# A weight split in two parts, a projection cut around a norm's transposes, one copy moved ahead of an exponential, and squares summed on VectorE

## The chip, the cores and the metric

The kernel runs on one core of one Trainium2 chip. The metric is device time in microseconds for one launch, the median of several runs. Engines are named as in the profile: PE is TensorE, DVE is VectorE, ACT is ScalarE, POOL is GpSimd, SP is SyncE, which here only issues DMAs.

## What is computed

One decoder layer on 256 tokens of width 1024 in float32, and a final norm. Cut to what matters here:

```python
h    = rmsnorm(x, ln_mix_g)
proj = h @ w_in                                   # lru_x | lru_gate | q | k | v
mixed = concat(rmsnorm(rg_lru(...) * gelu(gate)), rmsnorm(moba_attention(q, k, v)))
x = x + mixed @ w_out
xn, memn = rmsnorm(x, ln_cross_g), rmsnorm(mem, ln_mem_g)
q, k, v = xn @ w_cq, memn @ w_ck, memn @ w_cv     # 4 heads of width 256, 256 memory tokens
x = x + (softmax(q @ k.T / 16) @ v) @ w_co
x = x + peer_ffn(rmsnorm(x, ln_ffn_g))            # 128*128 experts, 8 heads, top 16 of each
out = rmsnorm(x, ln_final_g)
```

## The kernel before

Every large product is done with operands split in two fp32r parts, high and low, and three matmuls for each product (high by high, high by low, low by high).

**Projections.** The weights of all projections are cut into 38 units of 256 columns (`UNITS`). A unit's 1 MB arrives in one of four slots of `wraw`. ACT copies it into the high half of `wsp` (`w_high`, line 495), DVE subtracts that from the original for the low half (`w_low`, line 856; for the two units in `POOL_LOW` it is POOL, line 449), and PE runs 48 matmuls (`unit`, line 1349). There are two slots of `wsp`, so the halves of unit u+2 can be made once unit u is done. Unit 0 alone is split in two halves of four 128-row chunks each, to start early. PE waits for the low half of a unit through `wsplit`.

**Norms.** For a norm, DVE or ACT scales the rows into `xs` (semaphore `s_xs`, one count for each 128 tokens), PE transposes them into four PSUM banks (`transposes`, line 1319, 8 for each half of the tokens), ACT takes the high part out with the gain (`t_high`, line 532), and DVE the low part (`t_low`, line 880). The unit that follows is started with `fresh`, and so waits for each chunk of `t_low`. Around the second norm (`ln_cross`) stands unit 21, `U_CV3`, the last quarter of the memory's values: its operand is `memt`, which the norm does not touch. `after_norm` has ACT copy the first half of the weight of unit 23 (line 682, which waits until unit 21 is done), then `t_high`, then the second half (line 684).

**Cross attention.** For each head h, PE makes scores, DVE takes the maximum (lines 1063, 1065), ACT the exponential (`cross_exp`, line 615), DVE divides (line 959), PE transposes the probabilities (line 1455), ACT copies them to `ptr` (`probs_t`, line 625), PE multiplies by the values (`cross_pv`, line 1467), and ACT and DVE take the result out in two parts (`cross_out`, line 697; `cross_low`, line 1070). All engines work through lists written by hand, in order; DVE's there reads `cross_max(3)`, the low half of unit 27, `cross_low(2)`, `cross_low(3)`.

**Experts.** Routing writes gates into a map in HBM with 192 indirect DMAs of POOL (line 462); blocks of it come back as `wblk`. Meanwhile PE goes over the 128 key rows of `peer_u`, with 512 KB for each from HBM; then over those of `peer_v` (lines 1603, 1604), whose operand needs the map.

**The end.** The last two key rows are done chunk by chunk: for each of the eight chunks of 128 channels PE runs six matmuls (`v_chunk`, line 1614); DVE, which has by then put the residual on the sparse part (line 1298), adds the chunk (line 1302); ACT squares it into `ysq` (line 834) and multiplies by the gain (line 835); PE sums the squares over the partitions with a product by ones (`square_sum`, line 1620), two chunks behind. Then ACT takes a root (837), DVE a reciprocal (1304), PE broadcasts it (1660), DVE multiplies the eight chunks (1308), and SP and ACT send them out.

Of the kernel before, what the change touches and what calls it, by code (L numbers as in the profile page):

```python
# [82 lines left out]
WIDE0 = 80  # L83
ROUTE0 = 95


def build(nc, x, mem, par, wa, wx, w, keys_t, u_t, v, wmap, adump, sgate, sidx, xres, out):
    ctx = ExitStack()
    with ctx:
# [132 lines left out]
        s_ad, s_ws, s_fma, s_al = (sem(n) for n in ("s_act_dumped", "s_sparse_weights", "s_sparse_fma", "s_al_sums"))  # L222
        s_rtr, s_xe, s_xa = sem("s_residual_transposed"), sem("s_residual_taken"), sem("s_residual_added")
        s_us = sem("s_u_halves_added")
# [265 lines left out]
        def _(act):  # L490
# [74 lines left out]
            w_high(1)  # L565
# [112 lines left out]
            def after_norm(u, k, gain):  # L678

                act.wait_ge(s_wr[(u + 2) % WRAW], 16 * ((u + 2) // WRAW + 1))  # L680
# [30 lines left out]
            cross_out(1)  # L711
            cross_exp(3)
            probs_t(HEADS + 2, 2 * T)
# [118 lines left out]
            for c in range(DC):  # L832
                act.wait_ge(s_ya, c + 1)
                nc.scalar.activation(ysq[:, c], fin[:, c], ACT.Square).then_inc(s_fs, 1)
                nc.scalar.activation(fin[:, c], fin[:, c], ACT.Copy, scale=pcol("ln_final", c)).then_inc(s_fg, 1)
            act.wait_ge(s_ss, 1)
            nc.scalar.activation(fin_dev, acc[:, 0, 0:TT], ACT.Sqrt, bias=tcol[:, 3:4], scale=1.0 / D).then_inc(s_fd, 1)
            for c in range(1, DC, 2):
                act.wait_ge(s_fin, c + 1)
                act.dma_start(out[P * c:P * c + P, :], fin[:, c]).then_inc(s_outa, 16)  # L840
# [3 lines left out]
        def _(dve):  # L844
# [57 lines left out]
            w_low(1)  # L902
# [393 lines left out]
            for c in range(DC):  # L1296
                dve.wait_ge(s_ysp, c + 1)
                V.tensor_tensor(fin[:, c], fin[:, c], xr2[:, c], ALU.add).then_inc(s_xa, 1)
            for c in range(DC):
                dve.wait_ge(s_xa, c + 1)  # L1300
                dve.wait_ge(s_yc, c + 1)
                V.tensor_tensor(fin[:, c, NS:T], vbank(c)[:, 0:DT], fin[:, c, NS:T], ALU.add).then_inc(s_ya, 1)
            dve.wait_ge(s_fd, 1)
            V.reciprocal(fin_rec, fin_dev).then_inc(s_frc, 1)
            dve.wait_ge(s_fb, 1)
            dve.wait_ge(s_fg, DC)
            for c in range(DC):
                V.tensor_tensor(fin[:, c], fin[:, c], acc[:, 1, 0:T], ALU.mult).then_inc(s_fin, 1)
# [3 lines left out]
        def _(pe):  # L1312
# [10 lines left out]
            def unit(u, xin, fresh=None, part=(0, DC)):  # L1323


                if u == 0:
                    pe.wait_ge(s_w0l, 1)
                elif part[0] == 0:
# [63 lines left out]
            unit(1, xt)  # L1392
# [43 lines left out]
            unit(U_CV3, memt)  # L1436
            transposes(2, xs)

# [211 lines left out]
            for c in range(DC):  # L1650
# [3 lines left out]
                if c >= 2:  # L1654
# [45 lines left out]
```

## Time and profile before

| | us |
|---|---|
| median of 3 runs | 980.06 (979.57 to 982.13) |
| the profiled execution's own time | 980.02 |
| its span, first to last instruction | 978.2 |
| PE busy | 965.0 (99%) |
| DVE busy | 789.3 (81%) |
| ACT busy | 549.8 (56%) |
| POOL busy | 487.7 (50%) |
| mean granted TensorE clock | 0.997 |

The profiled execution's time is the span and 1.82 us around it. Times in the rows further down are microseconds from the start of the span; a duration behind a start is that of the instruction or of a merged run of them, and square brackets say how long the engine had been idle and what ended that.

### The profile page before, as it was taken

The numbers are of one execution on the slowest core, as the hardware profiler recorded it, in microseconds if no ns is written. First come the engines' busy times: TensorE is split into PE (matmuls) and PEld (weight loads), VectorE is DVE, ScalarE is ACT, GpSimd is POOL, SyncE is SP. The second block draws the span as 40 slices with busy tenths as digits, with TensorE's granted clock in tenths as the row PEclk, the third lists the DMA queues.
The fourth block names the chain that finished last, engine by engine and source line by source line (L and its number), as shares of the span: only waits on it lengthen the run. The fifth ranks groups of instructions, "written<-read, shape, count | busy, mean of one in ns | idle before, by whom it ended". The sixth has DMA issues, their size and how long they took to land.

```text
span 978.2 us, 18476 instructions
## 1 busy us (share of the span) xinstructions
PE 965.0 (99%) x7043; PEld 933.4 (95%) x7043; DVE 789.3 (81%) x1543; ACT 549.8 (56%) x979; POOL 487.7 (50%) x315
## 2 busy tenths in 40 slices
PE   8999999999999999999999999999999999999997
PEld 8999899999999999999998888889999999999997
DVE  5758666455999999999988787777899998989894
ACT  6776555545555646455464565546555555555554
POOL 1000001001388888888788888827388863323200
PEclk9999999999999999999999999999999999999998
DMA  9689764524637687878878877869999999999981
GB/s 319 211 295 339 246 228 152 204 87 133 212 55 206 169 212 181 212 171 202 204 197 203 192 174 195 201 195 317 324 356 354 358 361 365 344 353 365 392 287 44
DMA packets 134683, 235.12 MB, mean 240 GB/s; under 512 B 38656, under 2 KB 88576, under 8 KB 134240
## 3 DMA queue, kind: packets, MB, share of 16 engines
q1 hardware_dynamic: 97680, 208.14, 63.1%
q0 software_dynamic: 36224, 25.70, 14.1%
q8 instruction: 29, 0.48, 0.2%
q10 hardware_dynamic: 720, 0.57, 0.2%
q14 instruction: 30, 0.25, 0.1%
HBM read 216.38 MB, written 17.97 MB: 240 GB/s over the span
## 4 chain that ended last, share of the span: by engine, by line
PE 54%; POOL 32%; issue 7%; DVE 3%; DMA 2%; ACT 2%; DVEq 0%; POOLq 0%; ACTq 0%
POOL wmap L462 32%; PE acc L1349 18%; PE acc L1603 11%; PE bank L1603 10%; PE bank L1604 5%; PE acc L1604 5%; DMA wmap<-gate,widx 1%; DVE wsp L856 1%; PE bank L1467 1%; PE bank L1445 1%; PE bank L1378 0%; DMA wblk<-wmap 0%; ACT xt L532 0%; DMA xr<-x 0%; ACT wsp L495 0%
## 5 line engine op out<-in xcount | busy, mean ns | idle before, releaser
L462 POOL DMA_INDIRECT wmap<-gate,widx x192 | 322.3, 1679 | 90.9 <-issue 59.7
L738 ACT ACTIVATE hl<-raw 128x1024 fp32r<-128x1024 f32 x192 | 202.7, 1058 | 82.5 <-PE bank L1569 41.6
L1092 DVE TENSOR_TENSOR hl<-raw,hl 128x1024 fp32r<-128x1024 f32 x99 | 121.0, 1223 | 26.2 <-ACT hl L738 25.9
L1536 PE MATMUL bank<-xt,hl 128*128 128x256 f32 x480 | 135.9, 283 | 0.0
L1537 PE MATMUL bank<-xt,hl 128*128 128x256 f32 x480 | 135.8, 283 | 0.0
L1538 PE MATMUL bank<-xt,hl 128*128 128x256 f32 x480 | 135.7, 283 | 0.0
L485 POOL DMA_INDIRECT vg<-v,idx_v x48 | 74.1, 1544 | 118.8 <-DVE acc_s L1233 98.8
L1099 DVE TENSOR_TENSOR hl<-raw,hl 128x512 fp32r<-128x512 f32 x186 | 119.5, 688 | 17.0 <-ACT hl L738 15.7
L1603 PE MATMUL bank<-whl,hl 128*128 128x416 f32 x380 | 121.0, 368 | 0.7 <-DVE acc L1241 0.7
L1603 PE MATMUL acc<-whl,hl 128*128 128x416 f32 x380 | 121.5, 370 | 0.0
L1349 PE MATMUL acc<-xt,wsp 128*128 128x256 f32 x960 | 119.6, 285 | 1.6 <-DVE xt L880 0.9
L1349 PEld LDWEIGHTS acc<-xt,wsp 128*128 128x128 f32 x960 | 116.6, 191 | 2.7 <-issue 1.5
L856 DVE TENSOR_TENSOR wsp<-wraw,wsp 128x2048 fp32r<-128x2048 f32 x35 | 80.2, 2291 | 47.6 <-ACT wsp L495 47.2
L1568 PE MATMUL bank<-xt,hl 128*128 128x512 f32 x288 | 102.4, 399 | 0.0
L1604 PE MATMUL bank<-whl,hl 128*128 128x208 f32 x380 | 98.0, 258 | 0.0
L1604 PE MATMUL acc<-whl,hl 128*128 128x208 f32 x380 | 97.9, 258 | 0.0
L495 ACT ACTIVATE wsp<-wraw 128x2048 fp32r<-128x2048 f32 x35 | 66.9, 1913 | 53.7 <-PE acc L1349 53.7
L1537 PEld LDWEIGHTS bank<-xt,hl 128*128 128x128 f32 x480 | 92.0, 192 | 0.0
L1538 PEld LDWEIGHTS bank<-xt,hl 128*128 128x128 f32 x480 | 92.0, 192 | 0.0
L1536 PEld LDWEIGHTS bank<-xt,hl 128*128 128x128 f32 x480 | 91.9, 191 | 0.0
L476 POOL DMA_INDIRECT aw_s<-adump,idx_a x48 | 72.3, 1507 | 26.4 <-issue 14.3
L748 ACT ACTIVATE act_w<-bank 128x208 f32<-128x208 f32 x80 | 27.6, 345 | 97.1 <-PE bank L1538 96.7
(284 smaller groups left out, 2253.4 us busy)
## 6 DMA issues: line engine op xcount, KB each, us to landing
raw<-u_t SPq DMA_DIRECT2D x128, 512.0 KB, 4.5
raw<-v SPq DMA_DIRECT2D x128, 512.0 KB, 5.8
wmap<-zeros SPq DMA_DIRECT2D x6, 2048.0 KB, 11.7
wblk<-wmap SPq DMA_DIRECT2D x62, 192.0 KB, 6.0
wraw<-w_in SPq DMA_DIRECT2D x9, 1024.0 KB, 9.3
wraw<-w_pq SPq DMA_DIRECT2D x8, 1024.0 KB, 5.2
wraw<-w_ck SPq DMA_DIRECT2D x4, 1024.0 KB, 8.0
wraw<-w_cv SPq DMA_DIRECT2D x4, 1024.0 KB, 7.7
```

Of the source, the lines that this page charges most:

```text
L462: nc.gpsimd.indirect_dma_start(out=wmap, out_offset=bass.IndirectOffsetOnAxis(ap=set_ranks(widx, k)[:, h, r:r + 1], axis=0), in_=set_ranks ...
L738: nc.scalar.activation(eslot(k, 0, second), raw[:, k // 2, k % 2], ACT.Copy).then_inc(ready, 1)
L856: V.tensor_tensor(wsp[:, u % 2, 1], wraw[:, u % WRAW], wsp[:, u % 2, 0].bitcast(F32), ALU.subtract).then_inc(s_wl, 1)
L1092: V.tensor_tensor(eslot(k, 1, second), raw[:, k // 2, k % 2], eslot(k, 0, second).bitcast(F32), ALU.subtract).then_inc(ready, 1)
L1099: last = V.tensor_tensor(eslot(k, 1, False)[:, q], raw[:, k // 2, k % 2, q], eslot(k, 0, False)[:, q].bitcast(F32), ALU.subtract)
L1349: last = pe.matmul(dst, a, b, start=(c == c0 and n == 0), stop=(c == c1 - 1 and n == 2))
L1536: pe.matmul(dst, uh[:, c], xt[:, c, 0], start=(c == 0), stop=False)
L1537: pe.matmul(dst, uh[:, c], xt[:, c, 1], start=False, stop=False)
L1538: last = pe.matmul(dst, ul[:, c], xt[:, c, 0], start=False, stop=(c == DC - 1))
L1568: pe.matmul(dst, uh[:, c], flat(xt[:, c]), start=(c == 0), stop=False, skip_group_check=True)
L1603: pe.matmul(both, vh[:, q], whole, start=first, stop=False, skip_group_check=True)
L1604: last = pe.matmul(both[:, 0], vl[:, q], whole[:, 0], start=False, stop=False, skip_group_check=True)
```

## The change

**Unit 1.** ACT and DVE split the weight of unit 1 in two halves of four chunks, with a semaphore of its own for each half's first part (`s_wh1`, `s_wl1`), and PE runs unit 1 as chunks 0 to 3 and then chunks 4 to 7.

**Unit 21.** PE runs unit 21 as chunks 0 to 5, then the second norm's transposes, then chunks 6 and 7. In `after_norm`, for unit 21 only, ACT does `t_high` first and copies the weight of unit 23 behind it, whole.

**Head 2.** ACT copies the probabilities of head 2 before the exponential of head 3 rather than behind it.

**The end.** DVE puts the residual on chunk 7 behind the first chunk's addition. PE no longer sums squares between chunks: DVE adds the squares of chunks 1 to 4 to those of chunk 0 (`RUN` = 5), and PE sums that, and chunks 5, 6 and 7, behind its last chunk. ACT spreads the gains: those of chunks 0 to 3 stand between the squares, that of chunk 4 behind them, those of 5 to 7 behind the root. DVE's last products wait for each chunk's gain by itself.

```diff
--- before.py
+++ after.py
@@ -81,6 +81,7 @@
 HALVES = 0
 WEAVE = 92
 WIDE0 = 80
+RUN = 5
 ROUTE0 = 95


@@ -220,7 +221,9 @@
         s_raw = [sem(f"s_raw{i}") for i in range(4)]
         s_uh, s_ul, s_um, s_ua = (sem(n) for n in ("s_u_high", "s_u_low", "s_u_mm", "s_u_gelu"))
         s_ad, s_ws, s_fma, s_al = (sem(n) for n in ("s_act_dumped", "s_sparse_weights", "s_sparse_fma", "s_al_sums"))
+        s_wh1, s_wl1 = sem("s_w1_first_high"), sem("s_w1_first_low")
         s_rtr, s_xe, s_xa = sem("s_residual_transposed"), sem("s_residual_taken"), sem("s_residual_added")
+        s_run = sem("s_squares_run")
         s_us = sem("s_u_halves_added")
         s_stg, s_sst, s_sbk, s_ix = (sem(n) for n in (
             "s_sparse_staged", "s_sparse_stored", "s_sparse_back", "s_sparse_index"))
@@ -562,7 +565,9 @@
             act.wait_ge(s_wr[0], 16)
             split0(4, 8).then_inc(s_wh, 1)
             t_high(0, "ln_mix", xt, 4, DC)
-            w_high(1)
+            act.wait_ge(s_wr[1], 16)
+            for c0 in range(0, DC, 4):
+                nc.scalar.activation(wsp[:, 1, 0, c0:c0 + 4], wraw[:, 1, c0:c0 + 4], ACT.Copy).then_inc(s_wh1 if c0 == 0 else s_wh, 1)
             act.wait_ge(s_mem, 16)
             for t in range(TT):
                 squares(1, t, mr, kct[:].rearrange("p (t c) n -> p t (c n)", t=TT))
@@ -677,6 +682,10 @@

             def after_norm(u, k, gain):

+                if u == U_CV3:
+                    t_high(k, gain, xt)
+                    w_high(u + 2)
+                    return
                 act.wait_ge(s_wr[(u + 2) % WRAW], 16 * ((u + 2) // WRAW + 1))
                 act.wait_ge(s_wmm, u + 1)
                 nc.scalar.activation(wsp[:, u % 2, 0, 0:4], wraw[:, (u + 2) % WRAW, 0:4], ACT.Copy)
@@ -709,8 +718,8 @@
             w_high(U_CO + 1)
             cross_exp(2)
             cross_out(1)
+            probs_t(HEADS + 2, 2 * T)
             cross_exp(3)
-            probs_t(HEADS + 2, 2 * T)
             cross_out(2)
             probs_t(HEADS + 3, 2 * T)
             cross_out(3)
@@ -829,12 +838,22 @@
             for c in range(DC):
                 act.wait_ge(s_al, c + 1)
                 nc.scalar.activation(fin[:, c], vbank(c)[:, DT:T + DT], ACT.Copy).then_inc(s_ysp, 1)
-            for c in range(DC):
+            def fin_square(c):
                 act.wait_ge(s_ya, c + 1)
                 nc.scalar.activation(ysq[:, c], fin[:, c], ACT.Square).then_inc(s_fs, 1)
+
+            def fin_gain(c):
                 nc.scalar.activation(fin[:, c], fin[:, c], ACT.Copy, scale=pcol("ln_final", c)).then_inc(s_fg, 1)
+
+            for c in range(DC):
+                fin_square(c)
+                if c in (0, 1, 3, 5):
+                    fin_gain((c + 1) // 2)
+            fin_gain(4)
             act.wait_ge(s_ss, 1)
             nc.scalar.activation(fin_dev, acc[:, 0, 0:TT], ACT.Sqrt, bias=tcol[:, 3:4], scale=1.0 / D).then_inc(s_fd, 1)
+            for c in range(5, DC):
+                fin_gain(c)
             for c in range(1, DC, 2):
                 act.wait_ge(s_fin, c + 1)
                 act.dma_start(out[P * c:P * c + P, :], fin[:, c]).then_inc(s_outa, 16)
@@ -899,7 +918,10 @@
             dve.wait_ge(s_wh, 1)
             split0(4, 8).then_inc(s_wl, 1)
             t_low(0, "ln_mix", xt, 4, DC)
-            w_low(1)
+            for c0 in range(0, DC, 4):
+                dve.wait_ge(s_wh1 if c0 == 0 else s_wh, 1 if c0 == 0 else 2)
+                V.tensor_tensor(wsp[:, 1, 1, c0:c0 + 4], wraw[:, 1, c0:c0 + 4], wsp[:, 1, 0, c0:c0 + 4].bitcast(F32),
+                                ALU.subtract).then_inc(s_wl1 if c0 == 0 else s_wl, 1)
             for t in range(TT):
                 tile_norm(1, t, mr, mr)
             unit(0)
@@ -1293,18 +1315,28 @@
                     sparse_fma(c)
                     c += 1
             dve.wait_ge(s_xr2, 16)
-            for c in range(DC):
+            def residual_add(c):
                 dve.wait_ge(s_ysp, c + 1)
                 V.tensor_tensor(fin[:, c], fin[:, c], xr2[:, c], ALU.add).then_inc(s_xa, 1)
+
+            for c in range(DC - 1):
+                residual_add(c)
             for c in range(DC):
+                if c == 1:
+                    residual_add(DC - 1)
                 dve.wait_ge(s_xa, c + 1)
                 dve.wait_ge(s_yc, c + 1)
                 V.tensor_tensor(fin[:, c, NS:T], vbank(c)[:, 0:DT], fin[:, c, NS:T], ALU.add).then_inc(s_ya, 1)
+                if 2 <= c < RUN + 1:
+                    dve.wait_ge(s_fs, c)
+                    if c > 2:
+                        dve.wait_ge(s_run, c - 2)
+                    V.tensor_tensor(ysq[:, 0], ysq[:, 0], ysq[:, c - 1], ALU.add).then_inc(s_run, 1)
             dve.wait_ge(s_fd, 1)
             V.reciprocal(fin_rec, fin_dev).then_inc(s_frc, 1)
             dve.wait_ge(s_fb, 1)
-            dve.wait_ge(s_fg, DC)
             for c in range(DC):
+                dve.wait_ge(s_fg, c + 1)
                 V.tensor_tensor(fin[:, c], fin[:, c], acc[:, 1, 0:T], ALU.mult).then_inc(s_fin, 1)


@@ -1325,6 +1357,11 @@

                 if u == 0:
                     pe.wait_ge(s_w0l, 1)
+                elif u == 1:
+                    if part[0] == 0:
+                        pe.wait_ge(s_wl1, 1)
+                    else:
+                        wsplit(pe, u)
                 elif part[0] == 0:
                     wsplit(pe, u)
                     if u >= 2:
@@ -1389,7 +1426,8 @@
             keep_busy(4, acc[:, 3], ident[:])
             unit(0, xt, (s_tl, 0), part=(0, 4))
             unit(0, xt, (s_tl, 0), part=(4, DC))
-            unit(1, xt)
+            unit(1, xt, part=(0, 4))
+            unit(1, xt, part=(4, DC))
             transposes(1, mr)
             unit(2, xt)
             unit(3, xt)
@@ -1433,8 +1471,9 @@
             last.then_inc(s_gmm, 1)
             for u in range(U_OUT + 1, U_CV3):
                 unit(u, mixt)
-            unit(U_CV3, memt)
+            unit(U_CV3, memt, part=(0, 6))
             transposes(2, xs)
+            unit(U_CV3, memt, part=(6, DC))

             def cross_scores(h):
                 n = HEADS + h
@@ -1651,9 +1690,10 @@
                 pe.wait_ge(s_ysp, c + 1)
                 v_chunk(KEYS - 2, c)
                 v_chunk(KEYS - 1, c).then_inc(s_yc, 1)
-                if c >= 2:
-                    square_sum(c - 2)
-            square_sum(DC - 2)
+            pe.wait_ge(s_run, RUN - 1)
+            square_sum(0)
+            for c in range(RUN, DC - 1):
+                square_sum(c)
             square_sum(DC - 1).then_inc(s_ss, 1)
             pe.wait_ge(s_frc, 1)
             for t in range(TT):
```

How the instructions stand on the engines that the change moves, at three places. Buffer names are those of the text above; a row gives its line in its own file, the operation, the output and inputs, and the output's shape.

PE around unit 21 (rows with `memt` are unit 21, `mixt` is the unit before, `xt` the two units behind the norm). Before:

```order
L1431 MATMUL bank<-ones,lru 128x1 x4
L1349 MATMUL acc<-wsp,mixt 128x256 x144
L1349 MATMUL acc<-wsp,memt 128x256 x48
L1319 MATMUL bank<-ident,xs 128x128 x16
L1349 MATMUL acc<-xt,wsp 128x256 x96
L1445 MATMUL bank<-kct,qct 128x256 x4
```

The same place on PE, of the change:

```order
L1469 MATMUL bank<-ones,lru 128x1 x4
L1386 MATMUL acc<-wsp,mixt 128x256 x144
L1386 MATMUL acc<-wsp,memt 128x256 x36
L1351 MATMUL bank<-ident,xs 128x128 x16
L1386 MATMUL acc<-wsp,memt 128x256 x12
L1386 MATMUL acc<-xt,wsp 128x256 x96
L1484 MATMUL bank<-kct,qct 128x256 x4
```

Twelve of the 48 matmuls of unit 21 have moved behind the sixteen transposes.

ACT from the copy of unit 27's weight to the end of cross attention (`pbuf` is an exponential, `ptr` the copy of transposed probabilities, `oct` a head's output). Before:

```order
L495 ACTIVATE wsp<-wraw 128x2048
L615 ACTIVATE pbuf,stat<-bank,stat 128x256 x2
L697 ACTIVATE oct<-bank 128x2x256
L615 ACTIVATE pbuf,stat<-bank,stat 128x256 x2
L625 ACTIVATE ptr<-bank 128x512
L697 ACTIVATE oct<-bank 128x2x256
L625 ACTIVATE ptr<-bank 128x512
```

The same place on ACT, of the change:

```order
L498 ACTIVATE wsp<-wraw 128x2048
L620 ACTIVATE pbuf,stat<-bank,stat 128x256 x2
L706 ACTIVATE oct<-bank 128x2x256
L630 ACTIVATE ptr<-bank 128x512
L620 ACTIVATE pbuf,stat<-bank,stat 128x256 x2
L706 ACTIVATE oct<-bank 128x2x256
L630 ACTIVATE ptr<-bank 128x512
```

The first `ptr` copy, that of head 2, has gone ahead of the second pair of `pbuf`, the exponential of head 3. DVE's list there is the same in both.

DVE at the end (`fin<-fin,xr_61` adds the residual, `fin<-acc,fin` and `fin<-bank,fin` add a chunk). Before:

```order
L1298 TENSOR_TENSOR fin<-fin,xr_61 128x256 x8
L1302 TENSOR_TENSOR fin<-acc,fin 128x208 x4
L1302 TENSOR_TENSOR fin<-bank,fin 128x208 x4
L1304 RECIPROCAL stat<-stat 128x2
L1308 TENSOR_TENSOR fin<-fin,acc 128x256 x8
```

The same place on DVE, of the change, without the reciprocal and the last products, which follow as before:

```order
L1320 TENSOR_TENSOR fin<-fin,xr_61 128x256 x7
L1329 TENSOR_TENSOR fin<-acc,fin 128x208
L1320 TENSOR_TENSOR fin<-fin,xr_61 128x256
L1329 TENSOR_TENSOR fin<-acc,fin 128x208 x2
L1334 TENSOR_TENSOR ysq<-ysq 128x256
L1329 TENSOR_TENSOR fin<-acc,fin 128x208
L1334 TENSOR_TENSOR ysq<-ysq 128x256
L1329 TENSOR_TENSOR fin<-bank,fin 128x208
L1334 TENSOR_TENSOR ysq<-ysq 128x256
L1329 TENSOR_TENSOR fin<-bank,fin 128x208
L1334 TENSOR_TENSOR ysq<-ysq 128x256
L1329 TENSOR_TENSOR fin<-bank,fin 128x208 x2
```

Four additions of squares stand between the chunk additions, and the residual of the last chunk has moved behind the first chunk's addition.

## Rows read from the trace of the kernel before

**Rows 1.** The page's parts 1 and 4: busy time; the last chain's shares.

```profile
PE 965.0 (99%) x7043; PEld 933.4 (95%) x7043; DVE 789.3 (81%) x1543; ACT 549.8 (56%) x979; POOL 487.7 (50%) x315
...
PE 54%; POOL 32%; issue 7%; DVE 3%; DMA 2%; ACT 2%; DVEq 0%; POOLq 0%; ACTq 0%
```

**Rows 2.** Waits of PE, whole span: waiter, releaser, us in total, times, longest.

```profile
PE acc L1349 <- DVE xt L880: 0.9, 1, 0.9
PE bank L1603 <- DVE acc L1241: 0.7, 1, 0.7
...
PE acc L1349 <- DVE wsp L856: 0.6, 1, 0.6
```

**Rows 3.** Timeline at the start, 10 to 15 us.

```profile
11.65 1.23 DVE L894 TENSOR_TENSOR wsp<-wraw,wsp 128x1024 fp32r<-128x1024 f32 x1
12.79 1.65 DVE L880 SCALAR_TENSOR_TENSOR xt<-bank,pars,xt 128x256 fp32r<-128x256 f32 x4
12.92 1.96 ACT L495 ACTIVATE wsp<-wraw 128x2048 fp32r<-128x2048 f32 x1
```

**Rows 4.** The chain that ended last, 10 to 40 us: start, length, what.

```profile
14.91 2.30 DVE wsp L856
...
17.26 6.01 PE acc L1349 x48
...
25.02 11.51 PE acc L1349 x96
```

**Rows 5.** Timeline around unit 21 and the second norm, 155 to 177 us.

```profile
158.30 4.61 POOL L449 TENSOR_TENSOR wsp<-wraw,wsp 128x2048 fp32r<-128x2048 f32 x1 [24.51 <-ACT wsp L495]
...
159.70 1.15 ACT L675 ACTIVATE xs<-xr,stat 128x1024 f32<-128x1024 f32 x1 [0.23 <-DVE stat L872]
...
161.35 1.91 PE L1319 MATMUL bank<-ident,xs 128*128 128x128 f32 x16
161.61 1.06 ACT L682 ACTIVATE wsp<-wraw 128x1024 fp32r<-128x1024 f32 x1 [0.76 <-PE acc L1349]
...
163.52 3.23 DVE L880 SCALAR_TENSOR_TENSOR xt<-bank,pars,xt 128x256 fp32r<-128x256 f32 x8 [3.85 <-ACT xt L532]
...
164.15 11.91 PE L1349 MATMUL acc<-xt,wsp 128*128 128x256 f32 x96 [0.89 <-DVE xt L880]
```

**Rows 6.** POOL's small additions, line 434: ns shortest, median, longest; first and last start.

```profile
L434 POOL TENSOR_TENSOR lru<-lru x6: 724/742/1222, 94.8 to 133.0; 128x256 f32<-128x256 f32 x6
```

**Rows 7.** Timeline in cross attention, 198 to 207 us.

```profile
198.64 0.60 PE L1455 MATMUL bank<-ident,pbuf 128*128 128x128 f32 x4
...
200.69 0.59 ACT L625 ACTIVATE ptr<-bank 128x512 f32<-128x512 f32 x1
...
201.33 1.99 PE L1467 MATMUL bank<-ptr,vc 128*128 128x256 f32 x8 [0.67 <-ACT ptr L625]
201.56 2.29 DVE L856 TENSOR_TENSOR wsp<-wraw,wsp 128x2048 fp32r<-128x2048 f32 x1
...
204.00 0.69 DVE L1070 TENSOR_TENSOR oct<-bank,oct 128x512 fp32r<-128x512 f32 x1 [0.15 <-ACT oct L697]
...
205.03 1.89 PE L1467 MATMUL bank<-ptr,vc 128*128 128x256 f32 x8
```

**Rows 8.** The routing scatters, line 462: columns as in Rows 6.

```profile
L462 POOL DMA_INDIRECT wmap<-gate,widx x192: 1542/1554/3525, 259.1 to 639.9; - x192
```

**Rows 9.** Timeline of DVE where the first map blocks are used.

```profile
650.37 1.03 DVE L1221 TENSOR_TENSOR act_w<-act_w,wblk 128x384 f32<-128x384 f32 x2 [2.17 <-DMA wblk<-wmap]
```

**Rows 10.** The chain that ended last, from 961 us.

```profile
961.79 2.01 PE acc L1614 x18
...
968.87 0.78 PE bank L1614 x6
...
970.15 0.42 ACT ysq L834
```

**Rows 11.** Timeline of DVE, its last products.

```profile
972.90 2.74 DVE L1308 TENSOR_TENSOR fin<-fin,acc 128x256 f32<-128x256 f32 x8 [1.18 <-PE acc L1660]
```

## The prediction, on record before the run

> **What bounds the kernel now.** I read the page first. PE is busy for 965.0 of the 978.2 us of the span [rows 1], so it is idle for only 13.2, and nothing that leaves PE's own work as it is can bring more than that. Next, the list of waits says which idle stretches there are: the reader is to see four that the change goes at, each of them once in the run. Three are before the experts: 0.6 us before unit 1, for DVE's low half; 0.9 us behind the second norm's transposes, for DVE's `t_low` [rows 2]; and 0.67 us before head 2's product with the values, for ACT's copy of the probabilities [rows 7]. The fourth is the end, a chain of small steps that only the chain view shows. The 0.7 us before line 1603 [rows 2] is not among them, but it matters, since there two paths meet, as follows.
>
> The chain's shares give POOL 32% [rows 1]: the 192 routing scatters run from 259.1 to 639.9 us, one every 1.99 us ((639.9 - 259.1) / 191) [rows 8]. DVE then stands idle for 2.17 us until the first map blocks have come back at 650.37 [rows 9], and PE's stage on `peer_v` starts 0.7 us late. So from 259 us the scatters set the time, by 0.7 us, and PE is beside them. What is won before 259 us counts only if the scatters also start earlier. They do by the order of the work: the first one needs the first head's routing, which DVE makes from PE's key scores, and those stand behind all three places. Once started they wait for no other engine that the list names.
>
> **Unit 1.** PE's unit 1 alone, out of idleness, takes 6.01 us, two units without a pause 11.51 [rows 4]; so a unit behind another costs 5.755, and a start from idle costs 0.255 more. After the change: DVE is free of `t_low` at 12.79 + 1.65 = 14.44 [rows 3]. ACT's first half, about 1 of the 1.96 us from 12.92, is there at about 14.0. A half takes DVE 1.23 [rows 3], so the first is done at 15.67 and the second, right behind it, at about 16.8. PE is through with unit 0 at 17.26 - 0.63 = 16.63 and needs the second half only 24 matmuls later, 2.9 us. Neither half is waited for, and what is gained is 0.63 + 0.255 = **0.88 us**; bounds 0.63 (no start cost regained) and 0.90. DVE is through with the weight at 16.8 instead of 14.91 + 2.30 = 17.21 [rows 4], so the memory's norm behind it is not later.
>
> **Unit 21.** The twelve matmuls moved behind the transposes are 12/96 of 11.51, 1.44 us. The transposes then start at 161.35 - 1.44 = 159.91, and the first eight last about 0.9 (sixteen 1.91) [rows 5], to 160.8. The second eight need ACT's scaled rows, which are there at 159.70 + 1.15 = 160.85 [rows 5], about 0.1 with the semaphore: that nearly fits, a stall of 0.1. They end near 161.85, the twelve matmuls fill the time to 163.3, and unit 22 starts there, not at 164.15. In that time ACT's `t_high` starts at about 161.2 instead of behind the copy of line 682 (161.61, 1.06) [rows 5], and DVE's first `t_low` is there at about 162.5, 1.5 us earlier than the 164.0 at which it ends now; its eight take 3.23 [rows 5], 0.40 each, against PE's three matmuls per chunk, 0.36, so a lead of 0.8 does not run out. Besides the start, units 22 and 23 take 11.91 now; a pair out of idleness would take 11.51 + 0.255 = 11.77, and the 0.15 of waiting inside is regained too: 0.88 + 0.15 = **1.03 us**. The copy that ACT now makes later, whole, is ready near 166.1 (eight of `t_high` from 161.2 to about 164.2, then 1.96 [rows 3]) and DVE's low half near 168.4; PE needs it a unit behind 163.3, at 169.0.
>
> What is late next is POOL's low half of unit 22, ready at 158.30 + 4.61 = 162.91 [rows 5]: 0.4 before 163.3. DVE's `t_low` now runs beside its last 0.9 us. POOL's only other additions run between 0.724 and 1.222 us [rows 6], the longest beside a DVE operation; a stretch of the same 0.48 would put unit 22 at about 163.5 and take 0.2 away. I take none, since the median, 0.742, is close to the shortest; bounds of the term 0.8 and 1.05. The Trainium skill (SBUF — State Buffer, "Who interferes with whom") says that a VectorE instruction with two inputs in SBUF blocks a GpSimd instruction that reads SBUF, and that one with at most one such input does not; `t_low` has one input in PSUM. By that rule the sum stays as it is, and by the longest row it would be 0.2 less.
>
> **Head 2.** PE has the transposes of head 2 done at 198.64 + 0.60 = 199.24. ACT's copy, 0.59, is then there at 199.87, before PE is through with the twelve matmuls in between, at 201.33 - 0.67 = 200.66 [rows 7]. That wait goes. But DVE's list is not moved: `cross_low(2)` stands behind the 2.29 us of line 856 from 201.56, so it cannot start before about 203.8, where it now starts at 204.00 [rows 7], and ends at 204.5. Head 3's product with the values writes the bank that `cross_low(2)` reads, and starts at 205.03 now [rows 7]. Without the wait PE would be there 0.67 + 0.255 = 0.93 earlier, at 204.1, and it has to stand until about 204.55. The gain is then 205.03 - 204.55 = 0.48 less 0.1 for a start from idle (1.99 against 1.89) [rows 7]: **0.4 us**. Bounds: 0.3 if the exponential of head 3 is late by the 0.1 that the copy stands in its way, 0.93 if DVE is not late. The stall is not removed here; it moves from ACT's copy to DVE's `cross_low(2)`.
>
> **The end.** 18 matmuls, three chunks, take 2.01 us when nothing stands between [rows 10], 0.67 a chunk, so that eight would end at 961.79 + 8 × 0.67 = 967.15. They end at 968.87 + 0.78 = 969.65 now [rows 10]. Behind the last chunk the steps are the same as before (addition, square 0.42, its sum, root, reciprocal, broadcast, products): 2.5 us less, if nothing else is later. Three things could be. DVE has two operations a chunk for four chunks, at 0.34 each (eight in 2.74) [rows 11] 0.69 against 0.67, a lag under 0.1, and none for chunks 6 and 7, where it is caught up. PE's sums of chunks 0, 5 and 6 lie in the time in which the last chunk is added and squared, from 967.15 to about 968.1. The three gains left behind the root lie beside the reciprocal and the broadcast. **2.47 us**; bounds 1.9, with 0.3 of lag in every one of the last two chunks, and 2.6.
>
> **The sum.** 0.88 + 1.03 + 0.4 + 2.47 = 4.78. Against the profiled execution's 980.02 (978.2 of span and 1.82 around it) that is 975.24; the median is 0.04 higher than that execution: 975.3. The bounds of the terms give 3.6 to 5.5 less, 974.6 to 976.5.
>
> **Rivals.**
> *The first three gains are lost at the join.* If the scatters are paced by something that does not move with PE, for instance the DMAs beside them, the 2.31 us of the first three become idle time of PE where 0.7 is now. Only the end is left: 980.06 - 2.47 = 977.6. For it speaks that the chain leaves PE for 380 us; against it that the first scatter is released by DVE's routing and the rest of the list shows no other engine.
> *The end is set by DVE.* If each of the four additions of squares costs its whole 0.42 and 0.2 of waiting, DVE lags by about 1 us at chunk 5 and has regained 0.6 by chunk 7; the end gives 2.0 and the time is 975.7 to 976. For it: the additions wait for ACT's squares in order. Against: PE leaves 0.67 for each chunk and ACT has four gains where it had eight in that time.
> *The change does not do what it says.* Unit 22 waits for POOL instead of `t_low`, and head 3 for `cross_low` in full: 1.2 us less of gain, 976.5.
> *Slower.* The scatters themselves get longer: they go from 1.542 to 3.525 us [rows 8], so they do depend on what runs beside them. With 192 of them on the path, 25 ns more in the mean (1.3%) eat the 4.78, and from 40 ns on (7.7 us) the kernel is slower by 0.3%: 983. For it speaks the spread of the three runs, 2.6 us. Against: between 262 and 955 us the instructions of every engine stand as before, and are moved together.
>
> **How the numbers follow.** All four gains near their size: 0.64, 975.3. DVE setting the end: 0.08. Unit 22 and head 3 waiting: 0.06. Gains lost at the join: 0.14. Slower: 0.08. A difference of under 0.3%, 2.94 us, is what a measurement of this kernel can't tell from none; the first three cases lie beyond it (below 977.1), the fourth within. So faster 0.78, same 0.14, slower 0.08. The likeliest case's own range is 974.6 to 976.5; the range that leaves out no more than 2 in 10 goes to the fourth case, 974.5 to 977.7.
>
> **What would show it.** In the new profile PE has no wait before unit 1; unit 22 starts right behind the twelve matmuls, and the list of waits names neither `t_low` nor, for more than 0.2, POOL; head 2's product has no wait and head 3's has one of about 0.4 for DVE; the first scatter starts near 256.8 and the stage on `peer_v` still starts with a wait near 0.7, 2.3 us earlier; the matmuls of `v_chunk` run through in 5.4 us. I am wrong if the first scatter is earlier and the map blocks are not, if POOL's subtraction is longer than 4.61 by more than 0.4, or if DVE's chunk additions lie more than 0.3 behind PE's chunks at the end.

## The result, and the profile after

| | before | after |
|---|---|---|
| median of 6 runs each, us | 979.57 (978.93 to 982.13) | 973.88 (973.72 to 976.07) |
| ratio, 95% interval | | 0.994 [0.9927, 0.9954] |
| profiled execution, us | 980.02 | 973.73 |
| its span, us | 978.2 | 971.9 |

The change makes the kernel faster by 5.7 us in the medians and by 6.3 us between the profiled executions; 4.8 was forecast, and 973.88 lies 0.6 below the range. The interval of the ratio stands for 4.5 to 7.2 us, so the medians by themselves do not tell 5.7 from 4.8. Two landmarks split the 6.3 us of span: the start of the first routing scatter (before 259.1, after 256.7) and PE's first matmul of the last chunks, `v_chunk`, on PE's timelines before and after:

```profile
961.62 0.50 PE L1614 MATMUL acc<-whl,hl 128*128 128x208 f32 x3
...
957.98 0.50 PE L1653 MATMUL acc<-whl,hl 128*128 128x208 f32 x3
```

| stretch | before | after | difference | forecast |
|---|---|---|---|---|
| start to first scatter | 259.1 | 256.7 | 2.4 | 2.31 |
| first scatter to first `v_chunk` | 702.52 | 701.28 | 1.24 | 0 |
| first `v_chunk` to the end | 16.58 | 13.92 | 2.66 | 2.47 |

So the two stretches that the change edits came out near the forecast, and the stretch between them, in which every engine has the instructions that it had, is 1.24 shorter (the scatter's start is read to 0.1 us, so this holds to 0.1). The page's parts 1 and 4 of the changed kernel (against [rows 1]):

```profile
PE 961.8 (99%) x7027; PEld 931.2 (96%) x7027; DVE 790.9 (81%) x1548; ACT 548.9 (56%) x979; POOL 481.3 (50%) x315
...
PE 98%; DVE 1%; ACT 1%; DMA 0%; issue 0%; DVEq 0%
```

POOL held 32% of the chain and now holds none: the chain that ended last no longer leaves PE for the scatters. The list of PE's waits (against [rows 2]) says the same:

```profile
PE acc L1420 <- POOL zeros L416: 2.2, 1, 2.2
PE bank L1351 <- DVE xs L894: 1.5, 3, 0.9
PE acc L1700 <- DVE stat L1336: 0.6, 1, 0.6
PE bank L1506 <- DVE oct L1092: 0.3, 1, 0.3
```

The waits before unit 1, before unit 22 and before head 2's product (the first two were for `wsp` and `xt`) are gone, and head 3's product has the forecast wait for `oct`. The 0.7 before the stage on `peer_v`, for DVE's `acc`, is gone as well, and that nobody forecast.

**The first three places.** Unit 0 and the transposes behind unit 1, before (PE's timeline, then the chain):

```profile
10.60 6.02 PE L1349 MATMUL acc<-xt,wsp 128*128 128x256 f32 x48
...
23.27 1.75 PE bank L1319 x16
```

The chain at the start after (against [rows 4]), units 0 and 1 in one piece, then the transposes:

```profile
10.58 11.78 PE acc L1386 x96
22.36 1.75 PE bank L1351 x16
```

From unit 0 to the transposes 12.67 has become 11.78. Around unit 21 (timeline, against [rows 5]):

```profile
157.35 4.60 POOL L452 TENSOR_TENSOR wsp<-wraw,wsp 128x2048 fp32r<-128x2048 f32 x1 [24.51 <-ACT wsp L498]
...
158.75 1.15 ACT L680 ACTIVATE xs<-xr,stat 128x1024 f32<-128x1024 f32 x1 [0.23 <-DVE stat L891]
...
158.97 2.08 PE L1351 MATMUL bank<-ident,xs 128*128 128x128 f32 x16
...
160.81 1.68 PE L1386 MATMUL acc<-wsp,memt 128*128 128x256 f32 x12
161.31 3.22 DVE L899 SCALAR_TENSOR_TENSOR xt<-bank,pars,xt 128x256 fp32r<-128x256 f32 x8 [2.59 <-ACT xt L535]
...
162.32 11.68 PE L1386 MATMUL acc<-xt,wsp 128*128 128x256 f32 x96
```

Unit 22 starts behind the twelve matmuls with no wait named in its row. The sixteen transposes take 2.08 where they took 1.91: that is the forecast stall for ACT's scaled rows. In cross attention (timeline, against [rows 7]):

```profile
199.50 2.29 DVE L875 TENSOR_TENSOR wsp<-wraw,wsp 128x2048 fp32r<-128x2048 f32 x1
...
200.87 0.59 ACT L630 ACTIVATE ptr<-bank 128x512 f32<-128x512 f32 x1
...
201.70 0.69 DVE L1092 TENSOR_TENSOR oct<-bank,oct 128x512 fp32r<-128x512 f32 x1
...
202.53 1.96 PE L1506 MATMUL bank<-ptr,vc 128*128 128x256 f32 x8 [0.33 <-DVE oct L1092]
```

**The stretch between.** The scatters (against [rows 8]) and DVE's first use of the map blocks (against [rows 9]):

```profile
L465 POOL DMA_INDIRECT wmap<-gate,widx x192: 1541/1552/3532, 256.7 to 633.7; - x192
```

```profile
645.70 0.55 DVE L1243 TENSOR_TENSOR act_w<-act_w,wblk 128x384 f32<-128x384 f32 x1
646.58 0.56 DVE L1243 TENSOR_TENSOR act_w<-act_w,wblk 128x384 f32<-128x384 f32 x1 [0.32 <-DMA wblk<-wmap]
```

The train of scatters (from the start of the first to that of the last) takes 377.0 where it took 380.8, and DVE waits 0.32 for the blocks where it waited 2.17.

**The end.** Root and broadcast of the last chain before:

```profile
971.26 0.27 ACT stat L837
...
971.77 1.10 PE acc L1660 x4
```

The last chain after (against [rows 10]):

```profile
958.14 2.68 PE acc L1653 x24
960.83 2.68 PE bank L1653 x24
963.51 1.71 PE acc L1659 x16
965.22 0.02 issue
965.24 0.27 ACT stat L854
...
965.75 0.83 PE acc L1700 x4
```

The chunks run through in 2.68 + 2.68 = 5.36, PE's four sums of squares (sixteen matmuls) follow with no gap, and the root starts at 965.24, 7.26 behind the first `v_chunk` matmul; before it was at 971.26, 9.64 behind. Of the 2.66, this is 2.38; the other 0.28 is the broadcast behind it, 0.83 in the chain where it took 1.10 (0.81 and 1.09 on PE's timeline, as it is given from here on).

### The profile page after: what moved, and what is told of

The parts are those of the page before. It is cut to its first block, busy times and chain, and to the rows that moved or that the text cites. A ratio compares the mean times of both kernels' runs of the same rounds, so it can differ in the third digit from the quotient of the medians.

```text
span 971.9 us, 18453 instructions
## 1 busy us (share of the span) xinstructions
PE 961.8 (99%) x7027; PEld 931.2 (96%) x7027; DVE 790.9 (81%) x1548; ACT 548.9 (56%) x979; POOL 481.3 (50%) x315
## 4 chain that ended last, share of the span: by engine, by line
PE 98%; DVE 1%; ACT 1%; DMA 0%; issue 0%; DVEq 0%
PE acc L1386 23%; PE acc L1642 11%; PE bank L1642 11%; PE bank L1607 9%; PE bank L1576 8%; PE bank L1575 8%; PE bank L1577 8%; PE bank L1643 5%; PE acc L1643 5%; PE bank L1608 5%; PE bank L1560 1%; PE bank L1484 1%; PE bank L1351 1%; PE bank L1506 1%; PE bank L1415 0%; DMA xr<-x 0%
## 5 line engine op out<-in xcount | busy, mean ns | idle before, releaser
L465 POOL DMA_INDIRECT wmap<-gate,widx x192 | 319.0, 1662 | 90.4 <-issue 59.6
L875 DVE TENSOR_TENSOR wsp<-wraw,wsp 128x2048 fp32r<-128x2048 f32 x34 | 77.9, 2291 | 46.8 <-ACT wsp L498 46.4
L479 POOL DMA_INDIRECT aw_s<-adump,idx_a x48 | 69.8, 1454 | 28.1 <-issue 14.3
```

The source lines that it names most:

```text
L465: nc.gpsimd.indirect_dma_start(out=wmap, out_offset=bass.IndirectOffsetOnAxis(ap=set_ranks(widx, k)[:, h, r:r + 1], axis=0), in_=set_ranks ...
L875: V.tensor_tensor(wsp[:, u % 2, 1], wraw[:, u % WRAW], wsp[:, u % 2, 0].bitcast(F32), ALU.subtract).then_inc(s_wl, 1)
```

## The experiments

They ran in three sets, each on one chip together with runs of the kernel before. The three chips differ, and that of the first result is not noted.

### First set: was the shorter train the change's doing?

**The kernel before, once more** (no edit), and **both kernels with eight scatters left out**, those of the last head's second token tile, so that part of the routing map is missing (the waits that count the scatters are lowered with them, which is not shown):

```diff
-                        for r in range(nr):
+                        for r in range(nr if (t, h) != (1, PH - 1) else 0):
```

> The kernel before, unchanged, once more. Theory 1 (the train of 192 routing scatters has no fixed length: it differs from one execution of the same kernel to the next by several us, and PE's wait where the map is first used differs with it): the train, 380.8 us from first to last start in the profile shown, comes out between 376 and 383 and not within 0.3 of 380.8, and PE's wait before the stage on peer_v is anything from 0 to 3 us. Theory 2 (the length belongs to the kernel, and the change shortened it by moving POOL against DVE): 380.8 within 0.3 again, and PE's wait 0.7.

> The kernel before without the eight scatters of the last head of the second half of the tokens, so that part of the experts' gates is left out. The train is 16 us shorter and cannot be what PE waits for. By both theories PE has no wait before the stage on peer_v and the time is 1.2 us under that of the profiled execution of before, 978.8. By theory 1 the runs then also agree with each other within 0.5 us, since what differed between them is off the path; by theory 2 they spread as those of before do (3 us).

> The changed kernel without the same eight scatters. If the four places of the change are worth 0.89 + 1.14 + 0.37 + 2.66 = 5.06 us by the two traces, and the remaining 1.22 of the 6.3 between the two profiled executions is the wait at the join, the time is 973.7 and 5.1 under that of before_few; if the change itself does something at the join or between 260 and 950 us, the difference is 6.3.

| kernel | median, us | ratio to before | profiled | train | first `v_chunk` behind first scatter |
|---|---|---|---|---|---|
| before again | 979.07 (978.54 to 980.41) | 0.9999 [0.9987, 1.0011] | 978.56 | 376.9 | 701.43 |
| before, 184 scatters | 979.2 (978.41 to 985.52) | 1.0008 [0.9992, 1.0023] | 978.41 | 365.7 | 701.28 |
| after, 184 scatters | 973.82 (973.62 to 977.61) | 0.995 [0.9936, 0.9965] | 974.24 | 365.7 | 701.29 |

The kernel before, unchanged, had a train of 376.9 here, no wait for the map blocks, and no wait of PE before the stage on `peer_v`. DVE's row at the blocks in that run, without an idle time in front (against [rows 9]):

```profile
648.06 1.02 DVE L1221 TENSOR_TENSOR act_w<-act_w,wblk 128x384 f32<-128x384 f32 x2
```

So the train is shorter without the change too. Two profiles of one kernel, perhaps on two chips, do not show whether it goes by the execution or by the chip; but the six runs of the changed kernel in the first result lie in two groups, 973.72 to 973.94 and 975.88 to 976.07, which fits blocks in time and blocks late by execution, though only one of the six was profiled. Taking eight scatters out makes the train 11 us shorter still, and the stretch no shorter: below 377 PE's own work sets it. The lowest runs of the two kernels without these scatters differ by 978.41 - 973.62 = 4.79, the medians by 5.4, the profiled ones by 4.17 (the changed kernel's first scatter stands at 257.1 in that run, 0.4 later than in its first profile). What failed is the expectation that runs of such a kernel would agree closely: they still reach 985.52, so there are longer runs whose cause is not the train. Nor is the median, 979.2, below that of before in this set (978.91): late blocks do not show in the medians of this set.

### Second set: each part alone

Each is the kernel before with one of the four parts of the diff above (one execution each).

> The kernel before with the part on unit 1 alone. In the trace: unit 1 starts right behind unit 0 and the memory's transposes end 0.88 us earlier (24.1 in place of 25.02), the first scatter 0.9 earlier. By theory 1 the whole execution is anything from 0.9 less to 3 more or less, by the train; by theory 2 the train is 380.8 still or a fixed other length.

> The kernel before with the part on unit 21 alone. In the trace: units 22 and 23 end 1.0 to 1.15 us earlier (174.9 to 175.0 in place of 176.06), POOL's subtraction stays at 4.6 us and PE does not wait for it. If DVE's t_low beside it lengthened POOL, it would take up to 5.1 us and PE would wait for it by 0.1 or more.

> The kernel before with the copy of head 2's probabilities ahead of head 3's exponential alone. My working: 0.4 us at the end of head 3's product (206.5 in place of 206.92), with a new wait of 0.3 to 0.4 for DVE. The rival, that the wait simply goes: 0.93 us, and no wait.

> The kernel before with the end alone. From the first of the v_chunk matmuls to the end of the span: 16.6 us before, 13.9 in the changed kernel, so 13.9 to 14.1 here. The forecast had 2.47 of these; the 0.2 to 0.3 over it should stand in the broadcast, 1.09 us at the lower clock level before and 0.81 after, since PE reaches it with less idle time behind it: the broadcast takes about 0.8 here too.

| part alone | us | landmark, before | with the part | gain | forecast |
|---|---|---|---|---|---|
| unit 1 | 981.2 | unit 0 to transposes, 10.60 to 23.27 | 10.69 to 22.47 | 0.89 | 0.88 |
| unit 21 | 977.95 | end of unit 23, 176.06 | 175.08, all 0.15 later from the start | 1.13 | 1.03 |
| head 2 | 979.98 | end of head 3's product, 206.92 | 206.63, all 0.11 later from the start, 0.07 at head 2's transposes | 0.36 to 0.40 | 0.40 |
| the end | 977.34 | first `v_chunk` to root, 9.64 | 961.67 to 968.92 | 2.39 | 2.47 |

The four gains add up to 4.77 to 4.81; the sum of the prediction was 4.78. POOL's subtraction took 4.61 with unit 21 alone, as before, and with head 2 alone the wait for `oct` stands where it was forecast:

```profile
204.66 1.97 PE L1467 MATMUL bank<-ptr,vc 128*128 128x256 f32 x8 [0.33 <-DVE oct L1070]
```

The whole times don't add up like this (981.2 with the gain of unit 1, 979.98 with that of head 2, beside one run of before at 981.92), and taken by themselves they would be inconclusive. The trace says why: the train took 378.9, 377.0, 380.8 and 380.8 us in the four, and the stretch from first scatter to `v_chunk` 704.37, 701.31, 702.65 and 702.67. The end alone, chain from the chunks on:

```profile
961.83 2.68 PE acc L1636 x24
964.51 2.68 PE bank L1636 x24
967.19 1.71 PE acc L1642 x16
...
969.44 0.72 PE acc L1683 x4
```

It is the chain of the changed kernel, step for step, apart from the broadcast, 0.72 here.

### Head 3's product: the wait that was forecast

Run in the first set, the changed kernel with DVE's `cross_low(2)` ahead of the low half of unit 27:

```diff
             cross_max(3)
-            unit(U_CQ + 3)
             cross_low(2)
+            unit(U_CQ + 3)
```

> The changed kernel with cross_low(2) ahead of the low half of unit 27 in DVE's list. If the 0.33 us wait of PE before head 3's product is for cross_low(2) behind that low half, it goes, with 0.1 to 0.25 for the start from idle: 0.45 us faster in the trace at the end of head 3's product, 973.4 in time. If the wait is for something else (ACT's copy of the probabilities of head 3), nothing changes there.

Measured: 973.6 (973.11 to 975.73), ratio 0.9948 [0.9934, 0.9961]; profiled 973.61. Head 3's product, on PE's timeline:

```profile
202.10 1.89 PE L1506 MATMUL bank<-ptr,vc 128*128 128x256 f32 x8
```

The wait for `oct` is gone, the product ends 0.5 earlier than in the changed kernel (203.99 against 204.49), and the first scatter starts at 256.2, 0.5 earlier. So the stall stood where the prediction put it, in the order of DVE's list. The median hides it: the broadcast of the profiled run took 1.22 against 0.81. The lowest runs, 973.11 and 973.72, differ by 0.6; the medians alone don't separate the two kernels.

### Third set: are the map blocks what the stage waits for?

**The changed kernel once more** (no edit), and **the changed kernel with POOL held up** between the last scatter's landing and the first block's transfer, by four and by eight memsets of the buffer that the transfer then fills:

```diff
+            for i in range(4):
+                if i:
+                    pool.wait_ge(s_pad, i)
+                nc.gpsimd.memset(wblk[:], 0.0).then_inc(s_pad, 1)
+            pool.wait_ge(s_pad, 4)
             for p in range(2):
                 nc.gpsimd.dma_start(wblk[:, p], ...
```

> The changed kernel once more, unchanged. The train of scatters takes one of 377, 379 and 381 us as in the runs so far. Theory 1 (the fixed gain is 4.8 us, and the join costs 1.2 us at a train of 381 and nothing at 377): the profiled run is 973.3 to 974.3 at a train of 377 and 974.6 to 975.5 at 381, with a wait of PE before the stage on peer_v in the second case only. Theory 2 (the change itself shortened the train): the train is 377.0 again and the wait before that stage is absent, whatever the kernel before shows.

> The changed kernel, with four memsets of 128x768 on POOL between the last scatter's landing and the first map block's transfer, each waiting for the one before it; nothing else differs and the output is the same. Memsets of 512 and 1024 elements took 0.52 and 0.95 us at the start of the run, so each is an estimated 0.73 and the map blocks come about 3.5 us later. Theory 1 (the stage on peer_v is held by the later of PE's own work and the map blocks, and a difference of 3.8 us between trains costs about 1.2 us at the join): DVE waits for wblk by more than 2 us, PE waits before the stage on peer_v, and the time is 0.9 to 3.0 us above the changed kernel, 974.8 to 976.9 at a train of 377. Theory 2 (the missing wait had another reason, and the blocks are in time by a margin): DVE's wait grows, PE's does not, and the time is within 0.5 us of 973.9.

> The same with eight memsets, so that the map blocks come about 7.0 us later. Theory 1: each further us costs one us, so the time is 3.5 us above that of the run with four, 978.3 to 980.4. Theory 2: as with four, or still under 1 us above the changed kernel.

Before ran at 980.67 (978.51 to 984.29) on this chip. The changed kernel again: 975.88 (974.05 to 976.21), ratio 0.9946 [0.993, 0.9963], 4.8 us less; profiled 975.96. With four memsets 976.2 (975.29 to 979.08), profiled 976.29; with eight 977.5 (975.87 to 981.64), profiled 980.48. In the repeated run of the changed kernel the train took 378.9, and the wait was back. DVE at the blocks, then PE's waits there:

```profile
648.40 0.56 DVE L1243 TENSOR_TENSOR act_w<-act_w,wblk 128x384 f32<-128x384 f32 x1 [2.53 <-DMA wblk<-wmap]
649.53 0.56 DVE L1243 TENSOR_TENSOR act_w<-act_w,wblk 128x384 f32<-128x384 f32 x1 [0.57 <-DMA wblk<-wmap]
```

```profile
PE bank L1642 <- DVE acc L1263: 0.7, 1, 0.7
PE acc L1642 <- DVE hl L1114: 0.7, 1, 0.7
```

That the change itself shortens the train is refuted by this. But the expectation that 1.2 us go with a train of 381 and none with a shorter one is too simple: with 378.9 the stretch cost 2.2 more than in the first profile, and the time was 975.96, not below 975.5. What counts is when the blocks have landed, and that doesn't follow from the last scatter's start alone. With the memsets (POOL, then DVE, of the run with four):

```profile
641.80 3.14 POOL L475 MEMSET wblk<- 128x768 f32 x4 [4.58 <-DMA wmap<-gate,widx]
```

```profile
648.89 1.03 DVE L1248 TENSOR_TENSOR act_w<-act_w,wblk 128x384 f32<-128x384 f32 x2 [3.03 <-DMA wblk<-wmap]
```

and of the run with eight DVE's row, PE's two waits, and the windows of 5 us from 650 (start and end; length; busy time of PE, PEld, DVE, ACT, POOL; granted clock; DMA share; GB/s):

```profile
651.24 1.08 DVE L1248 TENSOR_TENSOR act_w<-act_w,wblk 128x384 f32<-128x384 f32 x2 [5.39 <-DMA wblk<-wmap]
```

```profile
PE acc L1647 <- DVE hl L1119: 2.9, 1, 2.9
...
PE bank L1647 <- DVE acc L1268: 0.4, 1, 0.4
```

```profile
650.00:655.00 5.00, 2.10 (x12) 1.61 (x11) 3.76 (x7) 2.04 (x6) 0.00 (x0) 1.00 0.55 160
655.00:660.00 5.00, 4.61 (x21) 3.99 (x20) 3.66 (x7) 2.24 (x8) 0.00 (x0) 0.62 0.63 238
660.00:665.00 5.00, 5.00 (x26) 4.90 (x25) 4.53 (x8) 3.44 (x5) 4.06 (x3) 0.70 0.58 175
```

Nothing but the blocks was held up. With eight memsets PE waited longer for it. With four it did not: the blocks took 3.7 us from issue to first use where they took 5.9 in the repeated run, and so were used only 0.5 later. All profiled runs side by side, in us behind the first scatter's start; "first use" is the start of DVE's first operation on a block:

| profiled runs | train | first use | DVE idle for blocks | PE's waits in the stage | first `v_chunk` |
|---|---|---|---|---|---|
| both with 184 scatters | 365.7 | 389.0 | none | none | 701.3 |
| before again, unit 21 alone, after, after with `cross_low` first | 376.9 to 377.0 | 389.0 | 0 to 0.3 | none | 701.2 to 701.4 |
| after with `cross_low` first and the product below | 380.7 | 391.1 | 2.1 | 0.6 | 702.4 |
| before, head 2 alone, the end alone | 380.8 | 391.3 to 391.4 | 2.2 to 2.3 | 0.7 | 702.5 to 702.7 |
| after again | 378.9 | 391.6 | 2.5 + 0.6 | 0.7 + 0.7 | 703.5 |
| unit 1 alone | 378.9 | 391.6 | 2.5 + 0.5 | 0.7 + 0.6; 0.2 at 932.3 | 704.4 |
| after, four memsets | 378.9 | 392.1 | 3.0 | 0.7 + 0.5 | 703.3 |
| after, eight memsets | 379.0 | 394.5 | 5.4 | 2.9 + 0.4 | 708.1 |

With the first use at 389.0 the stretch has one length for every kernel, and with a later one it is longer, by 1.1 to 6.8. Not all of that is the blocks': matmul by matmul against the first profile of the changed kernel, the run of unit 1 alone is 2.2 late behind its two waits, like the repeated run, and loses the other 0.9 between 840 and 943 us, in part for a row of `peer_v`:

```profile
932.27 0.46 PE L1615 MATMUL acc<-whl,hl3v 128*128 128x416 f32 x1 [0.20 <-DVE hl3v L1098]
```

In the run with eight memsets PE's waits are 3.3 of the 6.8; most of the rest is the granted clock, 0.62 and 0.70 for 10 us behind the wait, between the levels 0.50 (1.2 GHz) and 1.00 (2.4 GHz): by an estimate 5 × 0.38 + 5 × 0.30 = 3.4, or 2.7 if the starts behind the waits cost 0.8, as in the repeated run, whose clock stayed at 1.00 (2.2 for waits of 1.4). Four memsets more thus cost 4.2 us in the profiled runs, close to the 3.5 expected, but 1.3 in the medians: the runs with eight go from 975.87 to 981.64, the profiled one, 980.48, is among their longest, and only a profiled run tells when its blocks came.

### The broadcast at the end

**The changed kernel with `cross_low(2)` ahead as above, and one product on PE** behind the last sum of squares:

```diff
             square_sum(DC - 1).then_inc(s_ss, 1)
+            keep_busy(1, acc[:, 3], ident[:])
```

> The changed kernel with DVE's cross_low(2) ahead of the low half of unit 27, and besides one 128x128 product of the identity with itself on PE, into a bank that is no longer read, behind the last sum of squares, where PE otherwise stands idle for 0.55 us until the broadcast. Theory 1 (the granted clock falls in the broadcast because PE has been idle just before it): the broadcast takes 0.71 us as in the runs in which the clock had not fallen, and the time is 973.1, 0.5 below the profiled run with cross_low(2) ahead alone, whose broadcast took 1.22. Theory 2 (the clock falls there by the sparser work of the whole end, or by chance): the broadcast takes any of 0.71 to 1.22, as in the runs so far, and the time is 973.2 to 973.7.

Measured 975.1 (973.71 to 976.22), ratio 0.9945 [0.9928, 0.9963]; profiled 974.33, with a train of 380.7. PE's timeline at the end:

```profile
965.76 0.47 PE L1420 MATMUL acc<-ident 128*128 128x128 f32 x2
966.45 0.71 PE L1701 MATMUL acc<-ident,stat 128*128 128x128 f32 x4 [0.22 <-DVE stat L1336]
```

The broadcast took 0.71, and the profiled run's 974.33 is about the expected 973.1 and the 1.1 of late blocks. That doesn't decide it: 0.71 stands in five runs without the product too (before again, before with 184 scatters, the end alone, after again, after with eight memsets), and 1.22 in five others. Other traces answer the first theory. With unit 1 alone the granted clock was 0.67 from 971.60 to 971.70 and 0.50 from there on, while PE was still at its sums, until 972.26; with `cross_low(2)` ahead it was at 0.50 from 964.75, less than 0.1 us behind PE's last sum. There the idle 0.55 in front of the broadcast is not what lowered it. In the first profile of the changed kernel the clock fell at 966.2, within the broadcast, and in the run of before again only behind it. So the broadcast is short or long by when the fall comes, with the same 0.55 in front; what brings the fall stays open. The expectation that the end alone would make the broadcast 0.8, through less idle time, is not borne out either: behind the same end it took 0.71 to 1.22.

## Why the prediction was right in its terms and too high in its time

**Right, point by point.** Unit 1: 0.89 against 0.88, the start from idle included. Unit 21: 1.13 against 1.03, above its bound of 1.05: units 22 and 23 took 11.68 where 11.77 was forecast, and started a little earlier than worked out. (The sum's 0.88 for the earlier start should be 0.85 by its own times, 164.15 and 163.3.) The stall for ACT's rows and the run without a pause came as worked out, and POOL was not late. Its subtraction took 4.60, its last 0.64 beside DVE's `t_low` (4.61 before): the longer row that I weighed against it did not apply. That row, 1.22 from 118.32 before, lay for its first 0.6 beside DVE's subtraction of line 856, both of whose inputs are in SBUF; `t_low` has one in PSUM. The Trainium skill's rule (SBUF — State Buffer, "Who interferes with whom"), that a VectorE instruction with at most one input in SBUF does not contend with GpSimd, agrees with the 4.60. Head 2: 0.36 to 0.40 against 0.4, with the stall moved to `cross_low(2)`; its order was the cause, as the run with it ahead shows. The end: 2.38 against 2.47; DVE's additions did not hold up the chunks, and the rival that DVE sets the end falls. The 0.1 is missing because the steps behind the last chunk are not the same as before: they take 1.73 up to the root (963.51 to 965.24) where they took 1.61, since PE's four sums, 1.71 on end, now last longer than the addition and the square beside them. The first scatter: 256.7 against 256.8.

**The step that failed** is the base under the sum. The prediction took 980.02 as what the kernel before needs, said that "the scatters set the time, by 0.7 us", and that "the stage on `peer_v` still starts with a wait near 0.7". That wait belonged to the execution and not to the kernel. The scatters' train and the landing of the blocks behind it differ between executions of the same code, by up to 3.9 us of train, and the execution shown had late blocks: 702.52 - 701.28 = 1.24 us that a kernel with blocks in time doesn't have. The price was mis-sized as well: the listed wait is 0.7, and the other 0.5 is lost in the matmuls right behind it. The profiled execution after had them in time, so that 1.24 came on top of 4.8, and 0.28 of broadcast by its clock. With that 1.24 taken off, for blocks in time, the sum gives 980.02 - 1.24 - 4.78 = 974.0, and the profiled execution took 973.73; with blocks late the changed kernel gave 975.96. The range was too narrow on the low side because it held the join fixed; it should have reached 1.2 lower for that alone. In the medians, 0.5 of the 1.4 between 975.3 and 973.88 is the base itself, 980.06 from three runs and 979.57 from six, and 0.9 the gain of 5.7 in place of 4.8. That the profile after came with blocks in time, and with the shorter broadcast, is luck.

**The rivals.** That the gains get lost at the join needs scatters that don't move with PE; they moved by 2.4. In its place the join has a part of its own, which comes and goes on both kernels. That the scatters get longer by the change is refuted by the trains, 376.9 and 380.8 on the kernel before, 377.0 and 378.9 on the changed one. That they depend on what runs beside them no run here shows: the longest, 3.5 us, is the second of the train in every trace. The medians' 5.7 is not wholly taken apart: in the third set it was 4.8, and longer runs of either kernel that were not profiled can hold more than late blocks, such as the 0.9 us between 840 and 943 in the run of unit 1 alone.

## What to carry to other kernels

Where two paths meet with little between them, the wait in one profile is a sample and not a property: profile the kernel before twice, and work out the base for the wait present and for it absent. Compare two traces by landmarks (first scatter, first matmul of the last stage) rather than by whole spans; here one execution of each part, whose whole times didn't add up, gave four gains that add up to about 4.8. And follow each stall that an edit removes to the next entry in the lists of the engines involved: `cross_low(2)` stood there to be read, and moving it, too, gave back the 0.5 that the change left.

## What the runs showed of the hardware

The same 192 indirect transfers took 376.9 to 377.0, 378.9 to 379.0 or 380.7 to 380.8 us from the first start to the last, and nothing between, in twelve profiled executions of ten kernels, two of them profiled twice, each time with another length (380.8 and 376.9; 377.0 and 378.9). The trains part at two places: against that of before again, that of the changed kernel again falls 1.9 us behind between its 113th and 129th scatter, and that of the first profile of before by 1.9 there and by 1.9 between its 21st and 44th. What brings either step was not tried. The transfer of the two map blocks lands differently too: 391.27 - 386.93 = 4.3 us from POOL's issue to DVE's first use in the profile of before, 391.60 - 385.72 = 5.9 in the changed kernel again (both behind the first scatter's start), and 2.8 in the run with eight memsets. A wait of PE costs more than its length: the 0.7 and 0.7 in the repeated run cost 2.2 with the granted clock at 1.00, and behind the 2.9 of the run with eight memsets the clock was 0.62 and 0.70 for the next 10 us besides. The broadcast of four matmuls shows the clock's two levels in a single step: 0.71 us at 1.00 (before again), 1.22 at 0.50 (the changed kernel with `cross_low(2)` ahead).
